# A full-precision transformer stack on one core: gate groups in pairs, half chunks at the start, last squares summed on TensorE

## The edit

- Start: the first gain vector is loaded by itself; the first two chunks are loaded, rounded and subtracted in halves of eight blocks, in turn with the quarters of the activations; TensorE takes their blocks in the order of the halves. The constants are loaded from SyncE's queue ahead of the fourth chunk. Tiles 3 to 5 get banks 5 to 7, and the first sum of squares moves from tile 3, block 5, to tile 4, block 8.
- Attention: the scores of a head (`p2`) move from block 1 to block 5 of a tile. At the last head four tiles of the output projection are open to block 14, instead of three to block 12.
- Gate groups: two groups of 4 tokens at a time, in block 8 of a tile; seven pairs in every second tile, then 25 pairs over 30 tiles. One-hots of a pair are made one pair ahead, behind the eviction of a tile.
- Sums of an odd number: VectorE no longer adds the last square; TensorE sums ACC and the last square as two matmuls. In the gate stages VectorE makes that square, and the table for the norm is loaded ahead of it.
- The scans of the recurrence's last group are divided otherwise over the tiles, and one chunk at the entry of the recurrent layer is subtracted in halves.

```diff
@@ -332,7 +335,7 @@
...
         acc0[m] = acc1[m - 1] if m else 0
-        acc1[m] = acc0[m] + (15 if m % 2 else 4)
+        acc1[m] = acc0[m] + (14 if m % 2 else 4)
@@ -341,7 +344,7 @@
...
     for c in range(C_GLA, C_WO):
-        plan_dve(c, 5 if c == C_GLA + 3 else c % 3)
+        plan_dve(c, c + 2 if C_GLA + 3 <= c < C_GLA + 6 else c % 3)
     for c in range(C_WO, C_D0):
@@ -430,7 +433,8 @@
...
-    gate_at = [C_D0 + 22 + q * 43 // 64 for q in range(64)]
+    gate_at = [C_D0 + (22 + q if q < 14 else 35 + (q // 2 - 7) * 29 // 24) for q in range(0, NQ)]
+    gate_at = [gate_at[q - q % 2] for q in range(NQ)]
@@ -465,6 +469,7 @@
...
     RECUR_END = [(0,), (1,), (2, 3), (4,), (5, 6), (7, 8)]
+    RECUR_DVE = [(0,), (1,), (2, 3), (4,), (5, 6, 7), (8,)]
     L1 = Steps(sem("lru_dve"), ["u0"] + [(s, g, i) for g in range(8) for j in range(5)
@@ -479,18 +484,36 @@
...
+        def put_const(name, dst, src):
+            e.dma_start(dst, src).then_inc(s_const[name], 16)
+
+        def constants():
+            put_const("ones", ONES[:, :], d["ones"][:, :])
...
+
         p2 = d["p_2"].rearrange("p (l k t) -> p l k t", l=2, k=2)
+        w = VOFF["norm1_g"]
+        e.dma_start(VEC[:, w:w + KD], d["vecs"][:, w:w + KD]).then_inc(s_gain, 16)
         piece(0)
-        for c in range(NCH):
+        e.dma_start(RAW[:, 0, 0:1024], order[0][:, 0:1024]).then_inc(s_rawa[0], 16)
+        piece(1)
+        e.dma_start(RAW[:, 1, 0:1024], order[1][:, 0:1024]).then_inc(s_rawa[1], 16)
+        e.dma_start(RAW[:, 0, 1024:2048], order[0][:, 1024:2048]).then_inc(s_raw[0], 16)
+        piece(2)
+        e.dma_start(RAW[:, 1, 1024:2048], order[1][:, 1024:2048]).then_inc(s_raw[1], 16)
+        piece(3)
+        e.dma_start(VEC[:, KD:NVEC], d["vecs"][:, KD:NVEC]).then_inc(s_vec, 16)
+        for c in range(2, NCH):
+            if c == NRAW:
+                constants()
             if c >= NRAW:
...
             e.dma_start(RAW[:, c % NRAW, :], order[c]).then_inc(s_raw[c % NRAW], 16)
-            if c == 0:
-                e.dma_start(VEC[:, :], d["vecs"][:, :]).then_inc(s_vec, 16)
-                piece(1)
-            if c == 1:
-                piece(2)
-                piece(3)
             if c == C_L[0] + 4:
@@ -546,7 +569,9 @@
...
         if m % 2:
-            e.matmul(BANK[4][:, 0:T], ONES[:, :], ACC[:, :], start=True, stop=True).then_inc(s_sum, 1)
+            e.matmul(BANK[4][:, 0:T], ONES[:, :], ACC[:, :], start=True, stop=False)
+            e.wait_ge(s_sq, 16 * m + 16)
+            e.matmul(BANK[4][:, 0:T], ONES[:, :], SQ[:, 1, :], start=False, stop=True).then_inc(s_sum, 1)
         else:
@@ -564,6 +589,9 @@
...
                         wait_bank(e, c0 + i)
+                    if (c0, i) == (C_L[1], 3) and k == 0:
+                        e.wait_ge(s_half, 1)
+                    elif k == (8 if (c0, i) == (C_L[1], 3) else 0):
                         e.wait_ge(s_lo, c0 + i + 1)
@@ -692,24 +720,24 @@
...
-        for i in range(2):
-            e.wait_ge(s_lo, i + 1)
-            for k in range(8):
+        for i, k0, k1 in ((0, 0, 8), (1, 0, 8), (0, 8, 12), (1, 8, 12), (0, 12, 16), (1, 12, 16)):
+            if k0 == 0:
+                e.wait_ge(s_loa, i + 1)
+            if k0 == 8:
+                e.wait_ge(s_lo, i + 1)
+            for k in range(k0, k1):
                 e.wait_ge(s_al, k + 1)
-                block(e, psum(i), i, k, A, k, k == 0, False)
-        for i in range(2):
-            for k in range(8, KD):
-                e.wait_ge(s_al, k + 1)
-                ins = block(e, psum(i), i, k, A, k, False, k == 15)
-            ins.then_inc(s_used, 1)
+                ins = block(e, psum(i), i, k, A, k, k == 0, k == 15)
+            if k1 == 16:
+                ins.then_inc(s_used, 1)
         for c in range(C_GLA + 2, C_ATT):
             for b in tile(e, c, A):
-                if c == C_GLA + 3 and b == 5:
+                if c == C_GLA + 4 and b == 8:
                     summed(e, 0)
...
                 for b in tile(e, C_ATT + 3 * h + j, A):
-                    if b == 1 and j == 2 and h >= 1:
+                    if b == 5 and j == 2 and h >= 1:
                         att_pe(e, "p2", h - 1)
@@ -722,13 +750,13 @@
...
         n = 0
-        for i in range(3):
+        for i in range(4):
             e.wait_ge(s_lo, C_WO + i + 1)
...
                 e.wait_ge(GL.sem, GL.at(("lo", 3)))
-            for k in range(12):
+            for k in range(14):
                 if k >= 4 and i == 0:
@@ -738,20 +766,20 @@
...
                     att_pe(e, "p4", 10)
-                if n == 20:
+                if n == 36:
                     att_pe(e, "p2", 11)
-                if n == 30:
+                if n == 48:
                     att_pe(e, "p3", 11)
-                if n == 34:
+                if n == 54:
                     att_pe(e, "p4", 11)
                 n += 1
-        for i in range(3):
-            for k in range(12, 16):
-                if i == 0:
-                    e.wait_ge(AD[k % 2].sem, AD[k % 2].at(("lo", k - 4)))
+        for k in (14, 15):
+            e.wait_ge(AD[k % 2].sem, AD[k % 2].at(("lo", k - 4)))
+            for i in range(4):
                 ins = block(e, psum(C_WO + i), C_WO + i, k, M, k, False, k == 15)
-            ins.then_inc(s_used, 1)
-        for c in range(C_WO + 3, C_WO + 16):
+                if k == 15:
+                    ins.then_inc(s_used, 1)
+        for c in range(C_WO + 4, C_WO + 16):
             for _ in tile(e, c, M):
@@ -806,8 +834,9 @@
...
                         topk_index_pe(e, a)
-                if qs and b in (8, 14) and b // 14 < len(qs):
-                    gates_pe(e, qs[b // 14])
+                if b == 8:
+                    for q in qs:
+                        gates_pe(e, q)
@@ -1074,33 +1109,22 @@
...
     def act_first(e):
-
-
         e.preload_act_table_set(SETS["logexp"])
-        hi_to(e, 0)
-        e.wait_ge(s_vec, 16)
+        e.wait_ge(s_gain, 16)
+        for i in range(4):
+            e.wait_ge(s_xt[i], 16)
+            for k in range(4 * i, 4 * i + 4):
+                a_high(e, 0, k, vec("norm1_g", k))
+            for c, b in (((0, 0),), ((1, 0), (0, 1)), ((1, 1),), ())[i]:
+                first_high(e, c, b)
+        at_hi["n"] = 2
         for k in range(KD):
-            if k % 4 == 0:
-                e.wait_ge(s_xt[k // 4], 16)
+            if k == 4:
+                hi_to(e, 2)
             if k == 8:
-                hi_to(e, 1)
-            a_high(e, 0, k, vec("norm1_g", k))
-        hi_to(e, 2)
-        constants()
-        for k in range(KD):
-            if k == 8:
-                hi_to(e, 4)
+                hi_to(e, 3)
             square(e, 0, k, XT[:, k, :])
+        hi_to(e, 4)
         norm(e, 0)
@@ -1191,13 +1215,13 @@
...
             c = C_DOWN[p] + jj
-            for q in range(NQ):
-                if p == 0 and gate_at[q] == c - 1:
-                    gates_out(e, q)
             if jj == PARTS[p][1] - 1:
...
             hi_to(e, c + 2)
+            for q in range(NQ):
+                if p == 0 and gate_at[q] == c:
+                    gates_out(e, q)
             if p == 0 and jj < 2:
@@ -1350,17 +1374,20 @@
...
         for i in range(16):
-            if 4 <= i < 15:
+            if 4 <= i < 14:
                 hi_to(e, c0 + GATE_LEAD[i])
             sig(i)
-            if i:
+            if 0 < i < 15:
                 sqr(i - 1)
-            if 0 < i < 15:
+            if 0 < i < 14:
                 gain(i - 1)
             if i == 14:
+                hi_to(e, c0 + 18)
+                sqr(14)
                 hi_to(e, c0 + 19)
-        sqr(15)
-        norm(e, m)
+        e.preload_act_table_set(SETS["logexp"])
+        norm(e, m, loaded=True)
+        gain(13)
         gain(14)
@@ -1458,10 +1485,24 @@
...
+    def first_low(e, c, b):
+
+        e.wait_ge(s_hi if b else s_hia, c + 1)
+        w = slice(1024 * b, 1024 * b + 1024)
+        e.tensor_tensor(W_LOW[c][:, w], RAW[:, c, w], W_HIGH[c][:, w].bitcast(F32), ALU.subtract).then_inc(
+            s_lo if b else s_loa, 1)
+
     def lo_to(e, c):
...
             at_lo["n"] += 1
+
+    def lo_half(e, c, b):
+
+        e.wait_ge(s_hi, c + 1)
+        w = slice(1024 * b, 1024 * b + 1024)
+        e.tensor_tensor(W_LOW[c][:, w], RAW[:, c % NRAW, w], W_HIGH[c][:, w].bitcast(F32), ALU.subtract).then_inc(
+            s_lo if b else s_half, 1)
@@ -1632,19 +1673,21 @@
...
     def dve_first(e):
-        lo_to(e, 0)
+        e.wait_ge(s_gain, 16)
+        for i in range(4):
+            e.wait_ge(s_xt[i], 16)
+            for k in range(4 * i, 4 * i + 4):
+                a_low(e, 0, k, vec("norm1_g", k))
+            for c, b in (((0, 0),), ((1, 0), (0, 1)), ((1, 1),), ())[i]:
+                first_low(e, c, b)
+        at_lo["n"] = 2
         e.wait_ge(s_vec, 16)
-        for k in range(KD):
-            if k % 4 == 0:
-                e.wait_ge(s_xt[k // 4], 16)
-            if k == 8:
-                lo_to(e, 1)
```

(92 more changed lines are left out.)

## What the kernel has to compute

```python
def first_block(x, ...):          # gated linear attention and dilated attention, then PEER
    h = rms_norm(x, norm1_g) @ w_in
    ...
    x = x + mixed @ w_out                             # 2048 x 2048
    return x + peer_ffn(rms_norm(x, norm2_g), ...)

def peer_ffn(xn, w_query, sub_keys, expert_down, expert_up):
    # 8 heads: two top-16 of 128 sub-keys, then the top 16 of their 256 sums -> idx, gates
    out = gates * gelu(x . expert_down[idx]) @ expert_up[idx]   # 16384 experts, 128 per token

def second_block(x, p, ...):      # two layers: a pooling mixer, then an RG-LRU mixer
    for i in range(2):
        u, z = split(rmsnorm(x, g_pre[i]) @ w_in[i])            # 2048 x 8192
        y = mixer_i(u) * silu(z)
        x = x + rmsnorm(y @ w_out[i], g_post[i])                # 4096 x 2048
        gate = sigmoid(rmsnorm(x, g_ple_in[i]) @ w_ple_gate[i])
        x = x + rmsnorm((p[i] @ w_ple[i]) * gate, g_ple_out[i])
```

## The kernel as it stood

| what | before |
|---|---|
| time, median of 3 runs | 3443.36 us |
| time of the profiled execution | 3435.91 us |
| span of the profiled execution | 3434.6 us |
| TensorE (PE) busy | 3374.3 us, 98% |
| VectorE (DVE) busy | 2269.5 us, 66% |
| ScalarE (ACT) busy | 1651.4 us, 48% |
| GpSimd (POOL) busy | 249.8 us, 7% |
| granted TensorE clock, mean | 0.997 |
| loaded from and stored to HBM | 193 GB/s over the span |

### Its profile

One profiled execution on the slowest core, in us unless ns is written; L12 is line 12 of the kernel. 1 busy time (PEld: TensorE's weight loads), 2 busy tenths in 40 slices (PEclk: granted clock), 3 DMA queues, 4 the chain that ended last, 5 costly groups with the idle time before them and its releaser, 6 DMA issues.

```text
span 3434.6 us, 66422 instructions
## 1 busy us (share of the span) xinstructions
PE 3374.3 (98%) x29336; PEld 3352.4 (98%) x29336; DVE 2269.5 (66%) x2946; ACT 1651.4 (48%) x1771; POOL 249.8 (7%) x196
## 2 busy tenths in 40 slices
PE   8999999999999999999999999999999999999998
PEld 8999999999999999999999999999999999999998
DVE  5777679885555555554555577788646777787466
ACT  5444444455544344344444453333445667766455
POOL 0000000378810000000000000000000000000000
PEclk9999999999999999999999999999999999999999
DMA  6444465555666666655566645555555545555553
GB/s 245 150 140 179 169 221 183 174 198 208 218 233 215 219 220 209 235 195 197 196 215 217 207 175 209 187 195 184 205 191 180 189 161 201 192 186 183 209 174 134
DMA packets 124608, 669.45 MB, mean 195 GB/s; under 512 B 10848, under 2 KB 44384, under 8 KB 46368
## 3 DMA queue, kind: packets, MB, share of 16 engines
q1 hardware_dynamic: 86688, 622.65, 51.4%
q10 hardware_dynamic: 37632, 42.54, 3.6%
HBM read 643.39 MB, written 20.97 MB: 193 GB/s over the span
## 4 chain that ended last, share of the span: by engine, by line
PE 88%; DVE 6%; ACT 3%; issue 1%; DMA 1%; SPq 0%; ACTq 0%; DVEq 0%
PE PS L510 28%; PE PS L511 28%; PE PS L512 28%; DVE WL L1459 2%; PE PS L795 2%; ACT WH L967 1%; DVE WX L1459 0%; PE PS L675 0%; DVE A L1469 0%; DMA XT<-in_xt 0%; PE PS L690 0%; DVE OO L1982 0%; DMA A<-QKV 0%; DVE IG L2064 0%; PE PS L661 0%
## 5 line engine op out<-in xcount | busy, mean ns | idle before, releaser
L1459 DVE TENSOR_TENSOR WL<-RAW,WH 128x2048 fp32r<-128x2048 f32 x581 | 1331.9, 2293 | 880.5 <-ACT WH L967 880.1
L510 PE MATMUL PS<-A,WH 128*128 128x256 f32 x5536 | 1552.8, 280 | 21.5 <-DVE A L1469 18.7
L967 ACT ACTIVATE WH<-RAW 128x2048 fp32r<-128x2048 f32 x581 | 1112.5, 1916 | 888.5 <-PE PS L512 870.9
L511 PE MATMUL PS<-A,WH 128*128 128x256 f32 x5536 | 1535.4, 277 | 0.0
L512 PE MATMUL PS<-A,WL 128*128 128x256 f32 x5536 | 1535.2, 277 | 0.0
L510 PEld LDWEIGHTS PS<-A,WH 128*128 128x128 f32 x5536 | 1042.9, 188 | 26.2 <-DVE WL L1459 13.1
L511 PEld LDWEIGHTS PS<-A,WH 128*128 128x128 f32 x5536 | 1042.3, 188 | 0.8
L512 PEld LDWEIGHTS PS<-A,WL 128*128 128x128 f32 x5536 | 1042.0, 188 | 0.0
L510 PE MATMUL PS<-CO,WH 128*128 128x256 f32 x2048 | 566.0, 276 | 0.0
L511 PE MATMUL PS<-CO,WH 128*128 128x256 f32 x2048 | 566.0, 276 | 0.0
L512 PE MATMUL PS<-CO,WL 128*128 128x256 f32 x2048 | 566.0, 276 | 0.0
(11 more groups left out here) (275 smaller groups left out, 2861.8 us busy)
## 6 DMA issues: line engine op xcount, KB each, us to landing
RAW<-in_w_in SPq DMA_DIRECT2D x177, 1024.0 KB, 4.8
RAW<-in_peer_down SPq DMA_DIRECT2D x128, 1024.0 KB, 4.8
RAW<-in_peer_up SPq DMA_DIRECT2D x128, 1024.0 KB, 5.4
RAW<-in_w_out SPq DMA_DIRECT2D x80, 1024.0 KB, 4.7
RAW<-in_w_gate SPq DMA_DIRECT2D x32, 1024.0 KB, 4.8
RAW<-in_w_query SPq DMA_DIRECT2D x16, 1024.0 KB, 4.8
gates_away<-XT ACTq DMA_DIRECT2D x16, 1024.0 KB, 5.8
RAW<-in_pool_w SPq DMA_DIRECT2D x16, 1024.0 KB, 4.8
```

The costliest lines, as they stand in the source:

```text
L510: e.matmul(ps, wh, x[:, k, 0, :], start=first, stop=False, skip_group_check=True)
L511: e.matmul(ps, wh, x[:, k, 1, :], start=False, stop=False, skip_group_check=True)
L967: e.activation(W_HIGH[c], RAW[:, c % NRAW, :], ACT.Copy).then_inc(s_hi, 1)
L1459: e.tensor_tensor(W_LOW[c], RAW[:, c % NRAW, :], W_HIGH[c].bitcast(F32), ALU.subtract).then_inc(s_lo, 1)
```

## Measured

Change in run time: -0.32%.

The changed kernel takes 3428.54 us (median of 20 runs, 3423.88 to 3455.55) against 3440.13 us before (median of 20, 3434.99 to 3462.49): a ratio of 0.9968 with a 95% interval of 0.9954 to 0.9982. It is 0.32% faster, about 11 us; the interval reaches from 6 to 16 us. In the two profiled executions the span falls from 3434.6 to 3425.6 us.

What follows compares the result with a forecast made beforehand. TensorE, busy 98% of the span, was taken as the bound; -4.2 - 2.3 - 3.2 - 0.2 + 3.3 + 1.2 = -5.4 us, perhaps a microsecond more by the recurrence, gave 3437 us, range 3427 to 3446.

Steps and rivals of the forecast that it cites:

- Recurrence reordered: Recurrent layer: the reordered recurrence gives perhaps a microsecond more, on top of the summed -5.4 us.
- Gates: Gate groups: 8.2 us of eviction waits go, 0.2 to 0.5 us come in 19 adjacent intervals, about 5; 3.2 gained.
- A refill stall: Output projection, four tiles open at the last head: its fifth chunk waits for tile 0's buffer, about 3.3 us of stall.
- At the start: Start: halves give back about 3 us; 2.8 lost as the sixth chunk's split comes behind the norm; net -0.2.
- Scores of the first and last head: Attention: later score positions remove nearly all of the 4.2 us of waits at the first and last heads.
- Late sums: Two late sums: a ScalarE square, an addition and a table load leave the chain, 1 to 1.3 us each, 2.3 together.
- Three joined sums: Three joined sums inside busy stretches of TensorE add about 0.4 us each, 1.2 together.
- The strongest way to slower: GpSimd's pairs late by 1 us or more in every adjacent interval, 19 us, and longer refill stalls: 3455 us; slower 0.11.

## Review

### Why the prediction was right in sign and range and wrong in its steps

The main cause of the measured 11 us: two stages in which VectorE and ScalarE came too late for TensorE. Dividing the recurrence otherwise gained 5.7 us in the traces (alone it made the kernel 0.26% faster, 0.15 to 0.36), and evicting the gates in their own tile, in pairs made rarer beside the top-k, gained 5.8 us (putting the old groups back lost 0.20%). The forecast was 3437 us, 6.4 us faster than the 3443.36 us of three runs; measured were 3428.54 us against 3440.13 us. The sign and the range held, but the forecast gain is little more than half of the measured one, and it comes that near partly by luck, as steps missed both ways: in the traces the recurrence and the gates gave 7.3 us more than was forecast, and the start and the last head's stage 5 to 6 us less, 2.4 of them by chance. A change within 0.2% was held a little likelier (0.47) than one faster by more (0.42); 0.32% came.

- *Recurrence reordered, about 1 us.* This is the step that failed most, a term that was mis-sized: 5.7 us. The forecast gives no working for it, and none of its rows shows the waits that it removes, TensorE's seven for VectorE's low parts. In the kernel before, from 2760 to 3160 us:

```profile
PE PS L510 <- DVE WL L1459: 3.7, 7, 0.5
```

  They recur once in each of seven groups, and each costs more than itself: one recorded at 0.53 us lengthens two tiles of TensorE by 0.69 and 0.12 us. A matmul's record lasts 0.28 us, and in a full stream the next begins 0.11 us after its start, so by estimate 0.17 us of each stop lies inside a record. The group became 0.82 us shorter, as the product of 1.22 us in front of the subtraction moved where VectorE had room.
- *Gates, 3.2 us, as 8.2 us of waits go and 5 us come in adjacent intervals.* The 8.2 went; the 5 did not come. The step took 1.29 us for GpSimd's compare, a mean that holds waiting. By itself a compare takes 0.8 us (median 0.80 in either trace); only the one that meets VectorE's subtraction is held. In the changed kernel, GpSimd's compare and VectorE's subtraction (timelines):

```profile
781.07 1.72 POOL L1844 TENSOR_SCALAR OB<-IOTA,I2T,GTT 128x128 f32<-128x128 f32 x1 [1.26 <-PE PS L823]
782.77 3.36 POOL L1844 TENSOR_SCALAR OB<-IOTA,I2T,GTT 128x128 f32<-128x128 f32 x4
...
779.82 2.29 DVE L1486 TENSOR_TENSOR WL<-RAW,WH 128x2048 fp32r<-128x2048 f32 x1 [0.52 <-ACT WH L996]
```

  The first compare begins while the subtraction runs (to 782.11 us) and ends 0.7 us behind it; the next four take 0.84 us each. Six of a pair need about 6 us, less than the 7.24 us from one eviction of a tile with a pair to the next, so no wait is left. (That tile was set down at 7.5 us, with 0.13 us for each of 16 gate matmuls; they add 1.80 us, 0.11 each.)

  What remains is one collision at the end of the top-k, 3.9 us in two waits. The gain became 5.8 us because the old waits, too, cost more than they show: the seven tiles with them took about 10.8 us longer than like tiles without, and the two tiles with the new waits 6.1 us longer, 1.7 of them by 3.4 us at half the clock.

  The Trainium skill's page "SBUF — State Buffer", section "SBUF: two separate sides", says that VectorE's instruction with two SBUF inputs and a GpSimd instruction that reads SBUF exclude each other for the whole instruction; the trace agrees, with 1.72 us for the compare that met the subtraction and a median of 0.80. With the evictions alone moved, a compare lasted 6.00 us, through a whole row of VectorE's instructions, and ended 0.5 us after the last.
- *A refill stall of 3.3 us with four tiles at the last head.* Right, and measured at 3.7 us: the first of the four tiles ends only three blocks before the next tile, and the split of that tile's chunk takes 1.91 and 2.29 us behind it. But with the old wait of 2.3 us gone the stage was set down at 1 us of loss, and it lost 2.6 us up to the start of that matrix's seventh tile. What was left out is the slower clock behind the stall, in all three traces that have it. Rows of the changed kernel by stretch, for the start and for this stall (TensorE's busy us first, its granted clock the third number from the end):

```profile
40.00:44.00 4.00, 1.32 (x11) 1.12 (x10) 3.37 (x3) 4.00 (x3) 0.00 (x0) 1.00 0.12 14
44.00:48.00 4.00, 4.00 (x24) 4.00 (x23) 3.99 (x3) 0.20 (x1) 0.00 (x0) 0.57 0.88 346
370.00:376.00 6.00, 4.06 (x32) 3.75 (x30) 1.74 (x3) 1.91 (x1) 0.00 (x0) 1.00 0.00 0
376.00:380.00 4.00, 2.21 (x15) 2.22 (x16) 2.57 (x4) 2.22 (x2) 0.00 (x0) 0.85 0.42 113
```

  TensorE idles 2.7 us in the first line and runs at a mean clock of 0.57 in the second: 24 matmuls in 4 us instead of 37. Behind either wait the records give 3.4 us at 1.2 instead of 2.4 GHz, worth 1.7 us. With the old three tiles put back, the old wait was followed by such a stretch too, and the loss was 1.4 us: against that the four tiles cost 0.8 to 1.2 us in three traces, about the 1 us forecast. The trace of the changed kernel loses 2.4 us more in the next eleven tiles, at 5.65 us a tile instead of 5.44; two other traces with four tiles do not have this, so it is chance.
- *At the start 3 us given back and 2.8 lost.* Both happened: the first wait fell from 12.2 to 10.1 us and another 0.8 us went, and the sixth chunk, whose split stands behind the norm, cost 2.7 us. The clock behind that wait made the start 1.45 us slower, not 0.2 faster. With that chunk split ahead of the norm, the start became 3.0 us faster again.
- *Scores of the first and last head, 4.2 us.* Those waits went. In the attention stage the two traces differ by 3.8 us, but 1.7 of that is a stretch at half the clock behind the wait in the trace of before, which three other traces with the old wait there do not have. Two of these gain 2.2 us on the trace of before over that stage, so about 1.6 us are the change's, against 1.9 us of wait for the first head that went.
- *Late sums, 2.3 us together.* The one at the end held. The chain of the kernel before, behind the last tile (start us, us, what):

```profile
3418.46 0.10 DVE TMP L1632
...
3419.55 0.35 DVE EE L2014
...
3420.35 1.28 ACT L992
...
3421.65 0.48 ACT R L998
```

  and of the changed kernel:

```profile
3410.01 0.44 DVE TMP L1673
...
3411.38 0.44 DVE SQ L2076
...
3411.86 0.71 PE PS L574 x2
...
3412.60 0.48 ACT R L1033
```

  The table load of 1.28 us (L992) has left the chain, and the last stages gained 1.2 us. At the gate before the recurrent layer nothing was gained: from the start of the gate's last block to that of the recurrent layer's first, 7.14 us became 7.09, since ScalarE's rounding was moved behind a sigmoid there, so VectorE's subtraction ran into the last eviction. The first tile that follows lost 0.7 us, as 5.0 us of it instead of 3.6 lie at half the clock; a trace whose code there is the old one loses 0.9 us in the same way, so the change need not be the cause.
- *Three joined sums, 1.2 us.* The one in the query stage cost 0.4 us, as forecast, in three traces; the two at the late projections do not show.

The strongest way to slower that was named, GpSimd late by 1 us or more in each adjacent interval, did not come, for the reason given under the gates.

### What to carry to other kernels

Before a mean duration goes into a rate, look at its spread: a mean that hides waiting for another engine changes as soon as the order changes. Small waits that recur in every turn of a loop add up, and each costs more than it shows: seven of 0.5 us were worth 5.7 us here. An order that holds several tiles open ends them together, so the next chunk's split comes late: count the blocks between the end of a buffer's last use and the need of the chunk that takes it. Before a stage's loss in one pair of traces is put down to the change, look at other traces with the same code in that stage: two of the rows here held 2 us of chance.

### What the runs showed of the hardware

TensorE's stream of matmuls keeps one of two paces at a granted clock of 1.00, and the trace does not say why. Kernel before and the one with only the evictions moved, in the same stretch of the up and down projections (TensorE's busy us and records first):

```profile
1600.00:1700.00 100.00, 100.00 (x885) 100.00 (x884) 50.98 (x43) 41.88 (x41) 0.00 (x0) 1.00 0.56 193
```

```profile
1600.00:1700.00 100.00, 100.00 (x852) 100.00 (x851) 47.79 (x36) 40.03 (x36) 0.00 (x0) 1.00 0.55 190
```

885 and 852 matmuls in 100 us: 113 and 117 ns each, with nothing that waits. A tile of 48 takes 5.44 or 5.65 us. In that second trace the slower pace lasts from chunk 225 to chunk 337, which costs it 23 us, and the profiled execution of the recurrence alone has such a stretch in the pooling layer, 7.7 us. Nothing in either edit touches those stages. In the changed kernel's trace it costs 2.4 us in the output projection. So the experiments were read from differences within a stage and from the medians, not from one span. The pace was seen to change at a tile that begins with four added transposes: in the recurrent layer's first tiles 24 matmuls take 2.72 us ahead of that tile and 2.83 behind it in the kernel before, and 2.83 and 2.72 in the changed one.

Not every wait of TensorE is followed by a stretch at half the clock: ahead of the first head's scores a wait of 1.9 us is followed by 3.4 us at half the clock in the trace of before, and one of 1.8 us is not in the trace with only the evictions moved. For the last head's scores, two waits of 2.5 us (with the pairs alone, and with three tiles put back) are followed by it and three of 2.3 to 2.6 us are not. What decides that stays open.
